# A hybrid decoder step: weight casts behind the setup loads, B transposed on PE, activations transposed by row tile

### What is the reference?

```python
# s5: per group of 16 channels a complex diagonal state of 64
dt = exp(log_dt); ab = exp(dt * (a_re + i a_im)); bb = ((ab - 1) / a) * (b_re + i b_im)
x_t = ab * x_(t-1) + bb @ u_t ;  y_t = Re(c @ x_t) + d * u_t
z = gelu(y) @ w_glu ; out = z[:, :D] * sigmoid(z[:, D:])
# layer 0: x += s5(rmsnorm(x)); x += relu(rmsnorm(x) @ w_up)**2 @ w_down
# shared k, v = rmsnorm(x) @ w_kv
# layer 1: x += attention(rmsnorm(x) @ w_q, k, v) @ w_o; x += mlp(rmsnorm(x))
```

### Which lines change?

The casts are put in a list, and issued only once the loads of a2, DT, B and C have landed, on which they now wait. B is loaded with groups on the partitions (whole rows of 4 KB) and transposed on PE. `to_xt` goes by row tile: one bank holds the 8 feature tiles of one row tile, its transposes wait for that row tile of HN alone, and its copy names all of XT's resources as written.

```diff
+    def emit_casts(self, deps):
+        for (t, i, rpd, src) in self.cast_list:
+            o_ = self.dma("pool", t[i:i + rpd, :], src[i:i + rpd, :], r=deps, w=t.blk[i // 128:(i + rpd) // 128])
+            o_.exempt = True
+        self.cast_list = []
...
             for i in range(0, rows, rpd):
-                o_ = self.dma("pool", t[i:i + rpd, :], src[i:i + rpd, :], w=t.blk[i // 128:(i + rpd) // 128])
-                o_.exempt = True
+                self.cast_list.append((t, i, rpd, src))
...
-        dma("sp", Ba[0:64], b_re[0].rearrange("g n c -> n g c"), w=[Ba])
-        dma("sp", Ba[64:128], b_im[0].rearrange("g n c -> n g c"), w=[Ba])
-        dma("sp", Bb[0:64], b_im[0].rearrange("g n c -> n g c"), w=[Bb])
-        dma("sp", Bb[64:128], b_re[0].rearrange("g n c -> n g c"), w=[Bb])
+        Bc1 = sb("Bc1", [64, 2, 1024], F32)
+        Bc2 = sb("Bc2", [64, 2, 1024], F32)
+        bre_v = b_re[0].rearrange("g n c -> g (n c)")
+        bim_v = b_im[0].rearrange("g n c -> g (n c)")
+        dma("sp", Bc1[:, 0, :], bre_v, w=[Bc1])
+        dma("sp", Bc1[:, 1, :], bim_v, w=[Bc1])
+        dma("sp", Bc2[:, 0, :], bim_v, w=[Bc2])
+        dma("sp", Bc2[:, 1, :], bre_v, w=[Bc2])
+        nb_ = 0
+        for src, dst in ((Bc1, Ba), (Bc2, Bb)):
+            flat = src[:].rearrange("p h f -> p (h f)")
+            for c4 in range(4):
+                bk = self.bank()
+                def btf(e, bk=bk, flat=flat, c4=c4):
+                    ins = None
+                    for cc in range(4):
+                        ci = c4 * 4 + cc
+                        in_ = bass.AP(flat.tensor, flat.offset + ci, [list(flat.ap[0]), [16, 128]])
+                        ins = e.transpose(out=bk[:, cc * 64:(cc + 1) * 64], in_=in_, identity=identf[0:64, 0:64])
+                    return ins
+                op("pe", btf, r=[src, identf], w=[bk])
+                cp("act" if nb_ % 2 == 0 else "dve", dst[:, :, c4 * 4:(c4 + 1) * 4].rearrange("p g c -> p c g"),
+                   bk[:, 0:256].rearrange("p (c g) -> p c g", c=4), [bk], [dst])
+                nb_ += 1
...
         dma("sp", Cin2[:, :, 64:128], cre_v, w=[Cin2])
+        self.emit_casts([a2, DT, Bc1, Bc2, Cin, Cin2])
...
         def to_xt(src, src_res, perm=False):
             M, NT = cx["M"], cx["NT"]
-            for dt_ in range(8):
+            for r in range(NT):
...
-                def tf(e, bkb=bkb, dt_=dt_):
+                def tf(e, bkb=bkb, r=r):
                     ins = None
-                    for r in range(NT):
-                        ins = e.transpose(out=bkb[:, r * 128:r * 128 + M], in_=src[0:M, r, dt_ * 128:(dt_ + 1) * 128], identity=identb[0:M, 0:M])
+                    for dt_ in range(8):
+                        ins = e.transpose(out=bkb[:, dt_ * 128:dt_ * 128 + M], in_=src[0:M, r, dt_ * 128:(dt_ + 1) * 128], identity=identb[0:M, 0:M])
                     return ins
-                op("pe", tf, r=list(src_res) + [identb], w=[bk])
-                eng = "act" if dt_ % 2 == 0 else "dve"
+                rr_ = [src_res[r]] if len(src_res) == NT and NT > 1 else list(src_res)
+                op("pe", tf, r=rr_ + [identb], w=[bk])
+                eng = "act" if r % 2 == 0 else "dve"
                 if perm:
-                    o_ = XT[:, dt_, :].rearrange("p (q r l) -> p r q l", q=8, r=8)
-                    i_ = bkb[:, 0:1024].rearrange("p (r q l) -> p r q l", r=8, q=8)
-                    cp(eng, o_, i_, [bk], [XTd[dt_]])
+                    o_ = XT[:].rearrange("p t (q r l) -> p t q r l", q=8, r=8)[:, :, :, r, :]
+                    i_ = bkb[:, 0:1024].rearrange("p (t q l) -> p t q l", t=8, q=8)
+                    cp(eng, o_, i_, [bk], XTd)
                 elif NT == 8:
-                    cp(eng, XT[:, dt_, :], bkb[:, 0:1024], [bk], [XTd[dt_]])
+                    cp(eng, XT[:, :, r * 128:(r + 1) * 128], bkb[:, 0:1024].rearrange("p (t k) -> p t k", t=8), [bk], XTd)
                 else:
-                    cp(eng, XT[:, dt_, 0:M], bkb[:, 0:M], [bk], [XTd[dt_]])
+                    cp(eng, XT[:, :, 0:M], bkb[:, 0:1024].rearrange("p (t k) -> p t k", t=8)[:, :, 0:M], [bk], XTd)
```

### What did one profiled run look like?

How to read it: one execution, slowest core, us unless ns; L and a number is a source line. 1 busy time by engine, 2 the same in 40 slices (tenths; PEclk the granted TensorE clock), 3 DMA queues, 4 the chain that set the end, 5 groups by cost and what they waited for, 6 DMA issues and landing times.

```text
span 5607.1 us, 54908 instructions; the slowest of 8 cores (5579.0 to 5607.1 us)
## 1 busy us (share of the span) xinstructions
PE 3337.5 (60%) x17916; PEld 1642.7 (29%) x17916; DVE 1341.3 (24%) x2319; ACT 1161.1 (21%) x2081; POOL 985.6 (18%) x1162
## 2 busy tenths in 40 slices
PE   0001003795779457947893597579637957794355
PEld 0001002342334223423441343234323423342233
DVE  0106655102220441032105301330251022200011
ACT  0002210213321112143211212332103133210111
POOL 1000013320022233200223231003232300120111
PEclk9997555898789668977995799779858988896555
DMA  9981243342024523410344143004532420242264
GB/s 111 110 102 47 75 162 110 91 142 68 14 85 136 179 84 105 135 40 16 113 163 160 46 158 120 1 32 150 182 103 88 153 70 2 89 143 90 68 195 148
DMA packets 364451, 572.74 MB, mean 102 GB/s; under 512 B 46256, under 2 KB 245040, under 8 KB 360240
## 3 DMA queue, kind: packets, MB, share of 16 engines
q1 hardware_dynamic: 362208, 526.25, 29.1%
q0 software_dynamic: 1968, 42.99, 6.9%
HBM read 572.60 MB, written 86.38 MB: 118 GB/s over the span
## 4 chain that ended last, share of the span: by engine, by line
PE 53%; DVE 12%; DMA 11%; issue 7%; another core or an unknown queue 6%; ACT 6%; POOL 3%; SPq 1%; DVEq 0%; ACTq 0%; POOLq 0%
PE bank L900 16%; PE bank L915 16%; PE bank L867 4%; PE bank L1012 3%; DVE HN L272 3%; PE bank L1113 2%; DMA Pib<-sPi 2%; PE bank L839 2%; ACT XT L275 2%; DVE t1b L272 2%; DMA Wu<-wup 2%; POOL Zb L264 1%; PE bank L1045 1%; PE bank L1044 1%
## 5 line engine op out<-in xcount | busy, mean ns | idle before, releaser
L900 PE MATMUL bank<-XT,Wu 128*128 128x512 bf16 (+1 forms) x4608 | 934.4, 368 | 101.9 <-DMA Wu<-wup 101.9
L915 PE MATMUL bank<-Wd,Hh 128*128 128x512 bf16 (+1 forms) x4224 | 923.4, 381 | 19.2 <-DMA Wd<-wdn 15.8
L264 POOL TENSOR_TENSOR Hh<-Hh 128x512 bf16<-128x512 bf16 (+1 forms) x576 | 550.7, 956 | 2130.9 <-ACT Hh L275 2056.2
L264 DVE TENSOR_TENSOR Rt<-bank,Rt 128x512 f32<-128x512 f32 (+1 forms) x198 | 136.8, 691 | 2004.7 <-PE bank L915 1886.6
L900 PEld LDWEIGHTS bank<-XT,Wu 128*128 128x128 bf16 x4608 | 432.3, 102 | 600.2 <-issue 129.2
L915 PEld LDWEIGHTS bank<-Wd,Hh 128*128 128x128 bf16 (+1 forms) x4224 | 415.2, 99 | 524.4 <-issue 34.6
L275 ACT ACTIVATE Hh<-bank 128x512 bf16<-128x512 f32 (+1 forms) x576 | 319.9, 555 | 1159.4 <-PE bank L900 1155.2
L275 ACT ACTIVATE XT<-Rt 128x1024 bf16<-128x1024 f32 (+1 forms) x165 | 174.2, 1056 | 687.8 <-DVE Rt L264 387.3
L839 PE MATMUL bank<-identb,HN 128*128 128x128 bf16 (+1 forms) x1056 | 95.1, 275 | 337.0 <-DVE HN L272 336.4
L272 DVE SCALAR_TENSOR_TENSOR HN<-Rt,rstd,G 128x1024 bf16<-128x1024 f32 (+1 forms) x165 | 199.5, 1279 | 256.5 <-ACT rstd L275 180.5
L1372 PE MATMUL bank<-identb,HN 128*128 128x128 bf16 x256 | 33.7, 311 | 347.7 <-DMA Prb<-sPr 248.7
(11 more groups left out here) (286 smaller groups left out, 3535.9 us busy)
## 6 DMA issues: line engine op xcount, KB each, us to landing
Wu<-wup SPq DMA_DIRECT2D x144, 1024.0 KB, 7.1
Wd<-wdn SPq DMA_DIRECT2D x144, 1024.0 KB, 6.8
Wg<-wglu SPq DMA_DIRECT2D x20, 1024.0 KB, 9.9
Qrb<-sQr SPq DMA_DIRECT2D x32, 516.0 KB, 6.3
QBb<-sQB SPq DMA_DIRECT2D x32, 516.0 KB, 7.1
wup<-w_up POOLq DMA_DIRECT2D x16, 1024.0 KB, 178.0
wdn<-w_down POOLq DMA_DIRECT2D x16, 1024.0 KB, 251.8
Rt<-xp SPq DMA_DIRECT2D x32, 512.0 KB, 9.6
```

The source lines that it names most:

```text
L264: return self.op(eng, lambda e: e.tensor_tensor(out=out, in0=in0, in1=in1, op=alu), r, w)
L900: ins = e.matmul(bk[:, 0:ncol], lhsT=W[:, kt, f4 * 128:(f4 + 1) * 128], rhs=XT[:, kt, cols], start=(kt == 0), stop=(kt == 7))
L915: ins = e.matmul(self.banks[rl * 2 + dh][0:M, 0:512], lhsT=Hh[:, ft, rl * 128:rl * 128 + M], rhs=W[:, f4, dh * 512:(dh + 1) * 512], start= ...
```

### How fast was the old version?

| | |
|---|---|
| time, median of 3 runs | 5613.09 us (5606.16 to 5818.34) |
| the profiled execution: time, span | 5608.83 us, 5607.1 us |
| spans of the 8 cores | 5579.0 to 5607.1 us |
| mean granted TensorE clock, by core | 0.792 to 0.796 |
| PE busy | 3337.5 us (60%) |
| DVE, ACT, POOL busy | 1341.3, 1161.1, 985.6 us |
| chain that ended last: PE, DVE, DMA | 53%, 12%, 11% |
| chain: another core or an unknown queue | 6% |
| transposes of HN in `to_xt` (L839) | 95.1 us busy, 337.0 us idle before, 336.4 of it until DVE's HN |
| copies of XT on ACT (L279) | x100, 854 ns each |

### What was predicted before the run?

Weight casts delaying small loads bound the setup; in to_xt, PE and the copies following the last HN. 5613 - 107 (setup) - 13 (to_xt) = 5493 us, 2.1% less, between 5445 and 5540.

### What happened to the run time?

The edit saved 1.2% of the run time.

The change made the kernel 1.2% faster: the ratio of the times is 0.9883, 95% interval 0.9856 to 0.991, some 66 us of 5613. The forecast was 120 us, and the time lies above the range that I gave. By the ratio, 5613 us become 5548, and the interval stands for 5532 to 5563, so it begins inside the range, whose end was 5540. Runs in which the cores of one half of the chip had a clearly lower clock and took over 1% longer are left out of all ratios here; of the six left of the new kernel five took 5529 to 5548 us, and one, at 0.752 against 0.762, took 5580. The profiled executions differ by 76 us, 5607.1 against 5531.2 us in the span of the slowest core.

What follows compares the result with a forecast made beforehand.

Steps and rivals of the forecast that it cites:

- -107 for the setup: Setup: small loads go ahead of the weight casts, so the first chunk's rows load at 676 instead of 783 us.
- -13 for to_xt: to_xt: transposes hide under the norm, but serial copies eat most of the 6.3 us; 13 us saved in all.
- the wait for B, 240 us: Setup: the chain waits for B until 415 us behind the casts; 107 us saved of 240 the wait was worth.
- some 80, for 24 packets of 3.2 us: Setup table steps: three stores, 24 packets per engine, share engines with casts, so about 80 us instead of 6.
- the 28 us that I took for the computing of a step: Setup table steps: with 28 us of compute, steps land at 205, 315, 430 and the fourth at 470 us.
- I count 0 to 1 us for each of 20 calls and some 8 us in the sample part, 13 in all: to_xt: gain left after eight serial copies of 0.7 to 0.85 us eat most of the 6.3 us of transposes.
- My rival to the forecast: Setup: stores and next-stage loads get under one packet in turn; main near 720, about 5540 us; 0.41 within 2%.
- the way to a slower kernel: to_xt: slower than before only if, besides the slower setup, serial copies cost 4 us a call more; chance 0.03.

### Why was the prediction wrong, and where it was right?

The main cause of the outcome: putting the casts (the conversions of the weights to bf16 in DRAM) behind the small loads saved about 100 us of setup, and the new to_xt (the transposes of the normed rows, now by row tile) gave some 20 of them back. With the setup parts alone the kernel took 0.983 of the time before (5522 and 5527 us beside 5622); with the new to_xt alone it took 1.0039 (1.0021 to 1.0056); both together took 0.9883 (0.9856 to 0.991). The forecast was 5493 us, -107 for the setup and -13 for to_xt; the measured time is 5548 us. Of the 55 us between them to_xt makes 35 (-13 against +22) and the setup some 9 (-107 against -98 alone); the other 11 are not assigned, and the interval is wider than that.

1. **The setup was right in kind and nearly in size.** I said that the wait for B, 240 us, would in good part come back as waits of the table stores, at one cast packet for each store packet, and that main (the first load of the chunks' rows) would start at 676 instead of 783 us. On the slowest core it started at 688, and in the median of 8 cores 104 us earlier than before. The stores waited 98, 98 and 85 us in three table steps where I had some 80, for 24 packets of 3.2 us; they were 27, because each store adds one of 4 bytes, at 3.6. Part of the miss was made good by luck: the 28 us that I took for the computing of a step already hold the 6 us of its stores before, and it takes 22. In 10 us within such a wait the engines served 48 packets of each queue. With one store cut in two, at equal bytes, the wait grew to 135 us, at 36 packets.

2. **The step that failed is "I count 0 to 1 us for each of 20 calls and some 8 us in the sample part, 13 in all" for to_xt.** Its sign was wrong: measured alone it is +22 us. What the runs show of it:
   - The 16 calls behind a norm saved nothing: from the last normed row tile to the last copy 6.71 us before, 6.67 after. The transposes did hide under the norm, as I said, but each copy names all of XT, the tile that they fill, as written, so seven copies ran one behind the other on DVE and ACT. I had this wait, and took 0 to 1 us for what it left. With a resource for each row tile instead, the last copy ends after 2.39 us, and the kernel takes 0.973 (0.9708 to 0.9752) of the time before. Those copies have the same form and duration, so it is the false dependence that ate the gain of these calls.
   - The four GLU calls have no norm to hide under, and go from 6.8 to 9.5 us each, 11 us in all. I had the copies at 0.7 to 0.85 us; ACT's takes 1.01. The 854 ns of the profile's page was a mean over two shapes, 80 copies of 1013 ns and 20 small ones of 220.
   - I did not price PE's clock at all. The K/V projection starts at 1.2 GHz and has 0.82 of full clock in its first 10 us instead of 1.00. The matmuls of the GLU, Q and K/V projections took 23 us more. From the first K/V matmul to the next norm, the first Q matmul to the output projection and the first GLU matmul to the next norm, 1.3, 2.7 and 1.2 us more pass in a chunk (medians of 8 cores), 21 us in four. Behind a norm the idle wait is not the reason: with it cut from 6.9 to 2.6 us the K/V projection still started at 1.2 GHz and did the same 28 matmuls in 10 us, and the Q and K/V matmuls together took 246 us (242 in the changed kernel, 225 before). The transposes spread under the norm are what is left, and no run tested them alone. In the GLU calls the matmuls went back from 387 to 379 ns when the copies no longer waited for each other.
   - The sample part took 481.7 us before and 480.1 after from its first matmul to the end (medians of 8 cores), where I had counted 8 us of gain.

   11 us of GLU waits and 21 us at the lower clock are more than the 22 measured; where the other 10 come back was not traced.

3. **The range was too narrow on that side.** My rival to the forecast was a slower setup (5540 us). With the setup's measured gain and to_xt at -13 the time would have been 5502 us, well inside. The loss came from the part of the change that I took to be harmless, though I had myself written that its copies wait for each other; a cost of that kind stood only in the way to a slower kernel, at 4 us a call.

4. **The transposes of B on PE hardly matter.** With B's old loads and the casts put off, main started 5 us later than with the transposes; its four loads took 5 to 7 us each. And putting the casts off further, behind the table steps, made the tables ready 260 us earlier but main no earlier (676 us), because the waits moved to the next stage's loads and stores. How to take the rest of the old 240 us was not found.

### What carries over to other kernels?

In this kernel small transfers beside a bulk transfer paid by their number of packets, and not by their bytes. So put the few small loads that everything needs in front of the bulk, and count the packets of whatever must run beside it. When a loop over pieces is turned around, turn the tracking of its results around as well: a copy that claims the whole tile as written makes a chain of copies that were free to run on two engines. And price PE's clock when transposes are moved: hidden under a norm they no longer cost their own time, but the projection behind them began here at half the clock, whether 7 or 3 us of waiting lay between.

### What did the runs show that I had not expected?

- A store of half the bytes took nearly as long as a whole one beside the casts (1024 KB: 39 us; the two of 512 KB behind it: 30 and 29 us more), and cutting one in two raised the wait from 98 to 135 us. Each store has one packet of 4 bytes for each engine behind its rows, and the counts fit if it takes a turn too.
- The small transposed loads of B, 4096 runs of 64 bytes each, take 5 to 7 us with the engines to themselves.
- Behind 64 PE transposes in one run the clock was up: 0.67 during them, and 1.00 for the matmuls in the 10 us after. With the same 64 spread over some 10 us of norm it stayed at 0.50, though PE was busy for 7.1 of the 9.8 us, and the matmuls after had 0.78 to 0.82.
